# Moving the projection of the memory keys from the first block's mixer into the RWKV stage of a two-block fp32 kernel

## The chip, the cores and the metric

The kernel runs on one core of one Trainium2 chip. The metric is the device time of one execution, in microseconds (us). Three runs of the kernel before took 1595.8, 1596.73 and 1599.83 us, so its median is 1596.73 us. The engines that matter are TensorE (PE in the profile, with PEld for its weight loads), VectorE (DVE), ScalarE (ACT), GpSimd (POOL) and the DMA queue that SyncE feeds (SP).

## The reference

The input is 512 tokens of width 1024, in fp32. Two blocks follow each other.

```python
# first_block: 16 meta tokens ahead of x, then
z = u @ w_in                      # a, q, k, v, r, lr, ga, gb
p = multiscale_pool(a) @ w_pool_mix * pool_scale
y_a = p @ w_pool_out
o = gla_chunked(q, k, v, log_a)   # gated linear attention, chunks of 64
y_b = (rmsnorm(o) * silu(r)) @ w_gla_out
h = h + (sigmoid(ga) * y_a + sigmoid(gb) * y_b) @ w_out
h = h + square(relu(rmsnorm(h) @ w_ff1)) @ w_ff2
# second_block: convolution beside RWKV7, then attention to 256 memory rows, then a gated MLP
p = rms_norm(x) @ w_in_first
y = concat(conformer_conv(p), rwkv7_mix(p)) @ w_out
x = x + rms_norm(y)
kv = rms_norm(mem) @ wkv          # km = first half, vm = second half
s = (rms_norm(x) @ wq) . km;  x = x + rms_norm(softmax(s) . vm @ wo)
x = x + rms_norm(swiglu(rms_norm(x)))
```

The projection `kv` depends only on the input `mem`, so its two halves, the memory keys `km` and the memory values `vm`, can be made at any time before attention reads them.

## The kernel before

Weights stream through the core as units of at most 1 MB. A weight in fp32 is split into a high part, a rounded copy that ScalarE makes (`wh`, line 180), and a low part, the rest, that VectorE makes (`wl`, line 183); activations are split likewise. Each product is then three matmuls, high by high, high by low and low by high, all on line 171. A unit's two pieces of high part and two pieces of low part are 128x1024 each.

For the units in the list `EARLY` the low parts are made ahead, in the stage of the first MLP, stored to DRAM (`lo_scratch`), and read back by DMA when the unit comes up. For all other units VectorE makes the low part just before use.

The function `schedule()` writes one list of steps, and every engine runs its own share of that list in order. The steps of the main products stand in the order of the loops. Beside them run background generators, which put one step between two tiles, or several: `pl.rate` says how many per tile. `bg_gla` issues the gated linear attention (six levels of exponentials, products and score matmuls, then the states and norms). In the RWKV stage the order comes from the string `TURNS`: each letter advances one generator by a step (`c` and `g` the convolution on VectorE and on GpSimd, `p` the preparation of a head pair, `h` and `i` the heads of either parity, `f` the end of a head pair, `m` the memory values, `o` the output product), and a dot ends the steps of one place in the main order. In the attention stage a second string, `TURNS_2`, does the same.

In the first block the loops run: `a`, `k`, `q`, `v`, then `km` (4 units of 2 tiles, each tile 8 blocks of the inner dimension by 3 matmuls of 256 columns, so 192 matmuls), then `po` (the pool's output), `r`, `ga`, `gb`. Four pool products, `mix`, each one fp32 product of 512 columns (run as two passes), stand ahead of every second tile of `km`. The score `gla.score` of a level waits for POOL's and DVE's products of that level, these wait for ACT's exponential, and the next level's exponential waits for them. A tile of `r` is followed by a sigmoid on ACT (`ev.r`).

In the RWKV stage the four head pairs are chains of small matmuls (64x64 and 64x32) with an evaluation on VectorE or ScalarE between two of them; `vm` and the output product `wa` are the only large products that can stand between them. Memory values come as packets of six matmuls (`rows`, with `k0` and `k1`). At the end of this stage come `wb` and the attention's start: `evh.wb` adds half a tile on VectorE, `cols` sums squares on TensorE, POOL makes the root, `spread` broadcasts it on TensorE, and `xr.a` and `xr.b` normalise on VectorE. Then comes `wq`.

The lines that set the order around the change are these:

```python
EARLY = [n for n, u in enumerate(UNITS) if u[0] in ('cv', 'vm', 'wa', 'wb', 'wq') or ...]
while not has(("vm", 3, 1)):      # ahead of the convolution's spread, and of its output
e.wait_ge(("mm", "t.km", i), ("mem.rs.s",))        # ev.km on VectorE
pl.rate = 2                        # from r on: background steps for each tile
```

## Time and profile before

| what | value |
| --- | --- |
| median of three runs | 1596.73 us |
| the profiled execution | 1598.76 us, of which the span from the first to the last instruction is 1596.9 us |
| granted TensorE clock | 0.992 of full speed over the span |
| PE busy | 1554.9 us, 97% |
| DVE, ACT, POOL busy | 829.8, 648.1 and 376.8 us |
| chain that ended last | PE 88%, DVE 6%, issue 3% |

The page divides the span by engine, and follows back the chain of work that ended last. A busy PE is not a PE at its peak, since the ends of matmuls are modelled and overlap; the distance between the starts of two matmuls tells their rate. The four places that the change touches are the first block's mixer (60 to 290 us of the span), the first MLP (where the low parts of `EARLY` are made, 400 to 670 us), the RWKV stage (755 to 1060 us) and the start of attention (from 1060 us).

### The profile page before, as it was taken

How to read it: one execution, taken by the hardware profiler on the slowest of the kernel's cores; microseconds unless marked ns; L12 is line 12 of the kernel's file. 1: busy time of each engine (PE TensorE's matmuls, PEld its weight loads, DVE VectorE, ACT ScalarE, POOL GpSimd, SP SyncE). 2: the span in 40 equal slices, each digit the busy share in tenths (PEclk: the TensorE clock that was granted, in tenths of full speed). 3: DMA queues.
4: the chain of work that ended last, by engine and by line, in shares of the span. 5: the costliest groups of instructions: out<-in, count | busy, mean ns of one | idle time of the engine just before them, and what ended most of it. 6: DMA issues, size and time to landing. Idle time of an engine off the chain costs nothing.

```text
span 1596.9 us, 27596 instructions
## 1 busy us (share of the span) xinstructions
PE 1554.9 (97%) x11744; PEld 1279.7 (80%) x11744; DVE 829.8 (52%) x1290; ACT 648.1 (41%) x1019; POOL 376.8 (24%) x319
## 2 busy tenths in 40 slices
PE   8999999999999999999999988999999999999997
PEld 7887778888888888887877777779789888888877
DVE  6887523753455454545477866345427432333334
ACT  5444423443444352543465554444335322322222
POOL 0122211222011010241363251032023420330234
PEclk9999999999999999999999999999999999999999
DMA  6243212333667767634535221145122223232211
GB/s 252 84 142 113 80 54 79 111 126 134 238 245 244 256 240 264 224 108 169 199 120 185 79 105 62 56 182 187 53 80 80 81 104 106 79 106 91 94 63 70
DMA packets 49147, 213.40 MB, mean 134 GB/s; under 512 B 5248, under 2 KB 11008, under 8 KB 34048
## 3 DMA queue, kind: packets, MB, share of 16 engines
q1 hardware_dynamic: 49024, 211.63, 37.7%
q8 instruction: 93, 1.52, 0.4%
q14 instruction: 30, 0.25, 0.0%
HBM read 183.30 MB, written 28.31 MB: 133 GB/s over the span
## 4 chain that ended last, share of the span: by engine, by line
PE 88%; DVE 6%; issue 3%; ACT 1%; POOL 1%; DMA 0%; SPq 0%; POOLq 0%; DVEq 0%; ACTq 0%
PE ps L171 88%; DVE zf L183 2%; DVE zf L191 1%; DVE wl L183 1%; POOL zf L183 1%; DVE zr L191 1%; PE ps L174 1%; DVE ps L191 1%; ACT zf L177 1%; DVE zf L2513 0%; ACT zf L180 0%; ACT wh L180 0%; DMA wl<-lo_scratch 0%; ACT zr L180 0%; DMA zf<-in_xT 0%
## 5 line engine op out<-in xcount | busy, mean ns | idle before, releaser
L171 PE MATMUL ps<-zr,wh 128*128 128x512 f32 (+2 forms) x4028 | 1163.3, 375 | 9.6 <-ACT wh L180 5.7
L171 PEld LDWEIGHTS ps<-zr,wh 128*128 128x128 f32 x4028 | 722.8, 189 | 157.7 <-issue 7.3
L171 PE MATMUL ps<-zr,wl 128*128 128x512 f32 (+2 forms) x2008 | 742.7, 372 | 0.0
L183 POOL TENSOR_TENSOR zf<-zf 128x512 f32<-128x512 f32 (+1 forms) x230 | 271.2, 1186 | 705.3 <-ACT zf L177 478.6
L171 PEld LDWEIGHTS ps<-zr,wl 128*128 128x128 f32 x2008 | 377.7, 189 | 71.5
L183 DVE TENSOR_TENSOR wl<-raw,wh 128x1024 fp32r<-128x1024 f32 (+2 forms) x201 | 246.8, 1267 | 158.9 <-ACT wh L180 158.7
L180 ACT ACTIVATE wh<-raw 128x1024 fp32r<-128x1024 f32 (+2 forms) x243 | 240.5, 1038 | 154.9 <-PE ps L171 141.7
L177 ACT ACTIVATE zf<-zf 128x512 f32<-128x512 f32 (+2 forms) x232 | 128.0, 561 | 356.0 <-DVE zf L183 259.9
L183 DVE TENSOR_TENSOR zf<-ps,zf 128x512 f32<-128x512 f32 (+3 forms) x172 | 98.3, 578 | 178.7 <-PE ps L171 152.7
L171 PE MATMUL ps<-zf 64*64 64x64 f32 (+5 forms) x4024 | 150.7, 240 | 19.1 <-issue 8.7
L171 PEld LDWEIGHTS ps<-zf 64*64 64x64 f32 (+3 forms) x4024 | 113.2, 141 | 58.5 <-issue 41.2
L180 ACT ACTIVATE zr<-zf 128x512 fp32r<-128x512 f32 (+2 forms) x117 | 87.8, 777 | 152.5 <-POOL zf L183 132.0
L183 POOL TENSOR_TENSOR zr<-zf,zr 128x512 fp32r<-128x512 f32 x54 | 69.9, 1295 | 280.5 <-ACT zr L180 280.5
L180 ACT ACTIVATE zf<-ps 128x256 f32<-128x256 f32 (+2 forms) x160 | 72.3, 483 | 140.5 <-PE ps L171 132.6
L183 DVE TENSOR_TENSOR zf<-zf,ps 128x512 f32<-128x512 f32 (+2 forms) x112 | 56.5, 522 | 116.8 <-PE ps L171 116.3
L183 DVE TENSOR_TENSOR zr<-zf,zr 128x1024 fp32r<-128x1024 f32 (+2 forms) x63 | 72.1, 1146 | 59.5 <-ACT zr L180 59.3
L183 POOL TENSOR_TENSOR tn<-tn,cf_sb 128x2 f32<-128x2 f32 (+3 forms) x29 | 33.7, 1161 | 231.9 <-DVE tn L187 154.8
L191 DVE SCALAR_TENSOR_TENSOR zr<-zf,vecs_sb,zr 128x256 fp32r<-128x256 f32 (+1 forms) x72 | 49.1, 712 | 35.8 <-ACT zr L180 32.3
L180 ACT ACTIVATE zf<-zf,vecs_sb 128x512 f32<-128x512 f32 x73 | 50.5, 717 | 34.0 <-DVE zf L183 24.0
L191 DVE SCALAR_TENSOR_TENSOR ps<-zf,vecs_sb,ps 128x512 f32<-128x512 f32 (+1 forms) x93 | 61.1, 657 | 3.8 <-PE ps L171 3.1
L183 DVE TENSOR_TENSOR zf<-zf 128x512 f32<-128x512 f32 (+5 forms) x82 | 58.3, 729 | 9.2 <-ACT zf L177 8.1
L191 DVE SCALAR_TENSOR_TENSOR zf<-ps,zf 128x512 f32<-128x512 f32 x46 | 31.4, 688 | 54.6 <-PE ps L171 46.5
(91 smaller groups left out, 633.3 us busy)
## 6 DMA issues: line engine op xcount, KB each, us to landing
raw<-in_wstream SPq DMA_DIRECT2D x116, 1024.0 KB, 5.3
zf<-in_wstream SPq DMA_DIRECT2D x42, 512.0 KB, 4.9
lo_scratch<-zr SPq DMA_DIRECT2D x42, 512.0 KB, 4.8
wl<-lo_scratch SPq DMA_DIRECT2D x42, 512.0 KB, 4.1
zf<-in_xT SPq DMA_DIRECT2D x16, 256.0 KB, 3.8
raw<-in_wstream SPq DMA_DIRECT2D x4, 768.0 KB, 4.3
x_scratch<-zf SPq DMA_DIRECT2D x8, 256.0 KB, 2.1
zf<-x_scratch SPq DMA_DIRECT2D x8, 256.0 KB, 4.9
```

The lines of the kernel that those rows point to most:

```text
L171: return self.raw.matmul(out_, l, x, start=start, stop=stop)
L174: return self.raw.transpose(out_, in_, idn)
L177: return self.raw.activation(out_, in_, fn, bias=bias, scale=scale)
L180: return self.raw.activation(out_, in_, mybir.ActivationFunctionType.Copy, scale=scale)
L183: return self.raw.tensor_tensor(out_, a, b, o)
L191: return self.raw.scalar_tensor_tensor(out=out_, in0=a, scalar=s, in1=b, op0=o1, op1=o2)
```

## The change

The steps of `km` leave the first block. They become 32 packets `mk` of six matmuls in the generator of the memory values, behind `vm`, and `TURNS` is rewritten as a whole so that it has letters for them. `km` and `vm` now read the same split memory, so ScalarE's and VectorE's own copies for `km` (8 each) are dropped. The broadcast of the memory's root (`spread mem.rs`) goes along.

`km` joins the list `EARLY` in place of `wq`. Both are 4 units, so as many pieces are made ahead as before; `wq`'s eight pieces of low part are now made on VectorE in the attention stage, where `TURNS_2` has the splits of its units.

The four pool products stand ahead of the rows of the second unit of `v`. The gated linear attention gets 3, 3 and 4 steps per tile from `r` on where it had 2, with extra empty steps at its levels 4 and 5 and in its norms. The convolution's output goes to four other buffers (`CR`) and no longer waits for the last `vm`; its broadcast waits for the fourth preparation as well. The keys are stored in 8 pieces of 128 KB rather than 4 of 256 KB, and `kv_out`'s waits go away from `ev_po`.

```diff
-gcgp.gpghpchcc.c.ch.gccg.hcpg.cpgmcphc..cpph.ppgcghpcp.hg.hpcphgiicmchmmmffgpmmpcmiiccpmmiiggpmiciii
+hgpphcc.cgcgg.g.hcp.gphpchghccg.ccmggccg..cppp.pghch.h.mphccphmphmcmphcmpcimmipmmffmpmpicicmifpmimim
...
     for i in range(2):
         t("v", "w_in", 0, 8, (1024 + 256 * i,), 256, "M")
-    pair("km", "wkv_2", 0, 4)
...
         t("vm", "wkv_2", 0, 8, (1024 + 256 * i,), 256, "M")
+    pair("km", "wkv_2", 0, 4)
...
-EARLY = [n for n, u in enumerate(UNITS) if u[0] in ('cv', 'vm', 'wa', 'wb', 'wq') or ...
+EARLY = [n for n, u in enumerate(UNITS) if u[0] in ('cv', 'vm', 'km', 'wa', 'wb') or ...
...
+            for _ in range((4, 4, 5, 5, 5).count(lv)):
+                yield
             for tp in range(2):
...
             put("gla.sq", h)
             yield
+            if h:
+                yield
             pl.cols(f"gla.n{h}", "M")
...
         pl.rows(n, 4, "m")
         for i in range(4):
+            if uu == 1:
+                pl.drain(bgp)
+                pl.take("M", "in.mx", i)
+                put("mix", i)
+                pl.rel("M", "in.mx", i)
             pl.rows(n, i, "x")
...
-    pl.drain(bgp)
-    for uu in range(4):
-        n = pl.next_unit("km")
-        for j in range(2):
...
-    pl.rate = 2
-    for tag, cnt in (("r", 2), ("ga", 4), ("gb", 4)):
+    for tag, cnt, pl.rate in (("r", 2, 3), ("ga", 4, 3), ("gb", 4, 4)):
...
-        while not has(("vm", 3, 1)):
+        while not has(("vm", 3, 1), ("prep", 3)):
             yield
         pl.spread("conv.n", "M")
...
+        pl.spread("mem.rs", "M")
+        yield
+        for uu in range(4):
+            n = pl.next_unit("km", ahead=False)
+            pl.split(n + 1)
+            pl.load(n + 2)
+            yield
+            for j in range(2):
+                i = 2 * uu + j
+                pl.take("D", "t.km", i)
+                for k in range(0, 8, 2):
+                    put("mk", n, j, i, k, k + 2)
+                    if k == 6:
+                        put("ev.km", i)
+                        pl.rel("D", "t.km", i)
+                        mark("km", uu, j)
+                    yield
 
     def bg_out():
-        while not has(("conv",), ("vm", 3, 1)):
+        while not has(("conv",), ("km", 3, 1)):
...
     def conv_out(i):
-        e.wait_ge(("conv.sg", i), ("conv.x", i), ("mm", "t.vm", pl.base["vm"][3], 1))
-        e.stt(F(47 + i), ...
+        e.wait_ge(("conv.sg", i), ("conv.x", i))
+        e.stt(F(CR[i]), ...
...
     def ev_km(i):
-        e.wait_ge(("mm", "t.km", i), ("mem.rs.s",))
-        e.tt(kv_tile(i), ps("t.km", i)[:, 0:256], MR, MUL).then_inc(*e.up("t.km", i))
+        e.wait_ge(("mm", "t.km", i), ("mem.rs.s",), ("kv.out", i // 2 - 1, i % 2) if i >= 2 else ...)
+        e.tt(km_out[i % 2], ps("t.km", i)[:, 0:256], MR, MUL).then_inc(*e.up("t.km", i))
```

Three places show how the steps now stand.

The first is ScalarE's queue in the stretch where `po` ends and `r` begins. The rows `zf<-zf` are absolute values, exponentials and sigmoids (`gla.exp` and `ev.r`), `zf<-ps` is a tile of `po`, `wh<-raw` is a high part, and `ACT_TABLE_LOAD` brings the table of the function that follows. Before:

```order
L177 ACTIVATE zf<-zf 128x512 x4
L180 ACTIVATE wh<-raw 128x1024 x2
L177 ACT_TABLE_LOAD
L177 ACTIVATE zf<-zf 128x512 x2
L180 ACTIVATE wh<-raw 128x1024 x2
L177 ACTIVATE zf<-zf 128x512 x2
L177 ACT_TABLE_LOAD
L177 ACTIVATE zf<-zf 128x512
```

Now:

```order
L177 ACT_TABLE_LOAD
L177 ACTIVATE zf<-zf 128x512 x2
L177 ACT_TABLE_LOAD
L177 ACTIVATE zf<-zf 128x512 x3
L177 ACT_TABLE_LOAD
L177 ACTIVATE zf<-zf 128x512
L180 ACTIVATE wh<-raw 128x1024 x2
L177 ACTIVATE zf<-zf 128x512 x2
L177 ACT_TABLE_LOAD
L177 ACTIVATE zf<-zf 128x512 x3
L177 ACT_TABLE_LOAD
L177 ACTIVATE zf<-zf 128x512
```

The exponentials of levels 4 and 5 now stand between the sigmoids of `r`, so the tables change at each crossing; the program has 14 table loads where it had 10.

The second is TensorE's queue in the RWKV stage, ahead of `gh` of the third head pair and behind it. Rows of 64 are the heads' small matmuls, `cf_sb,tn 64x128` is a broadcast at the end of the second head pair and `zf 128x512` its gate. Before:

```order
L171 MATMUL ps<-zf 64x32 x32
L171 MATMUL ps<-cf_sb,zf 64x64 x16
L171 MATMUL ps<-zf 64x32 x16
L171 MATMUL ps<-cf_sb,zf 64x64 x16
L171 MATMUL ps<-zf 64x64 x16
L171 MATMUL ps<-zf 64x32 x32
L171 MATMUL ps<-zf 64x64 x32
L171 MATMUL ps<-cf_sb,tn 64x128 x8
L171 MATMUL ps<-zf 128x512
L171 MATMUL ps<-zf 64x64 x90
```

Now, where `zr,wh` and `zr,wl` of 128x256 are the packets `mk`:

```order
L171 MATMUL ps<-zf 64x64 x16
L171 MATMUL ps<-zf 64x32 x32
L171 MATMUL ps<-zr,wh 128x256 x2
L171 MATMUL ps<-zr,wl 128x256
L171 MATMUL ps<-zr,wh 128x256 x2
L171 MATMUL ps<-zr,wl 128x256
L171 MATMUL ps<-zf 64x32 x16
L171 MATMUL ps<-cf_sb,zf 64x64 x16
L171 MATMUL ps<-zf 64x64 x32
L171 MATMUL ps<-cf_sb,tn 64x128 x8
L171 MATMUL ps<-zf 128x512
L171 MATMUL ps<-zr,wh 128x256 x2
```

Before, nothing large stood between these small steps; now a packet of six matmuls stands after every few of them. The 32 packets stand at 21 places of the queue: 15 with one packet, one with two, five with three.

The third is VectorE's queue at the start of attention. The rows `zf8<-ps,zf` are `evh.wb`, `tn<-ps` takes the sum of squares out of PSUM, and `ps<-zf8,vecs_sb,ps` is the first `xr.a`. Before:

```order
L183 TENSOR_TENSOR zf8<-ps7,zf34 128x256
L183 TENSOR_TENSOR zf8<-ps2,zf34 128x256
L183 TENSOR_TENSOR zf8<-ps1,zf55 128x256
L187 TENSOR_SCALAR tn<-ps6 128x2
L183 TENSOR_TENSOR zf8<-ps0,zf55 128x256
L191 SCALAR_TENSOR_TENSOR ps4<-zf8,vecs_sb,ps3 128x256
```

Now:

```order
L183 TENSOR_TENSOR zf8<-ps6,zf34 128x256
L183 TENSOR_TENSOR zf8<-ps3,zf34 128x256
L183 TENSOR_TENSOR wl1<-raw1,wh1 128x1024 x2
L183 TENSOR_TENSOR zf8<-ps2,zf55 128x256
L187 TENSOR_SCALAR tn<-ps7 128x2
L183 TENSOR_TENSOR zf8<-ps5,zf55 128x256
L191 SCALAR_TENSOR_TENSOR ps0<-zf8,vecs_sb,ps4 128x256
```

Two pieces of low part of `wq`'s first unit (`wl1`) now stand between the fourth and the fifth half tile of `wb`, ahead of the sum of squares.

## Rows read from the trace of the kernel before

**Rows 1.** The page: the engines' busy time, and the chain by engine.
```profile
PE 1554.9 (97%) x11744; PEld 1279.7 (80%) x11744; DVE 829.8 (52%) x1290; ACT 648.1 (41%) x1019; POOL 376.8 (24%) x319
PE 88%; DVE 6%; issue 3%; ACT 1%; POOL 1%; DMA 0%; SPq 0%; POOLq 0%; DVEq 0%; ACTq 0%
```

**Rows 2.** Busy time by stretches; the first row names the columns.
```profile
core 0: us, PE busy (x) PEld busy (x) DVE busy (x) ACT busy (x) POOL busy (x), PEclk, DMA share, GB/s
60.00:145.00 85.00, 83.78 (x793) 72.20 (x792) 69.94 (x116) 41.20 (x62) 14.52 (x11) 1.00 0.37 125
876.00:935.00 59.00, 51.81 (x1369) 45.19 (x1362) 45.61 (x109) 33.65 (x69) 17.62 (x14) 0.97 0.27 96
935.00:970.00 35.00, 31.75 (x662) 25.94 (x660) 26.43 (x56) 17.34 (x33) 17.54 (x13) 0.95 0.19 70
970.00:1003.00 33.00, 28.19 (x995) 25.27 (x987) 19.81 (x55) 14.07 (x32) 3.93 (x4) 0.90 0.20 72
1003.00:1060.00 57.00, 56.14 (x734) 42.26 (x727) 17.81 (x45) 18.80 (x34) 3.27 (x2) 1.00 0.23 84
```

**Rows 3.** The chain of waits from 755 to 1060 us, by line.
```profile
by line: PE ps L171 83.0%; issue 4.5%; DVE zf L183 3.4%; PE ps L174 2.3%; DVE zf L191 2.2%; ACT zf L177 1.5%; DMA wl<-lo_scratch 1.3%; ACT zf L180 0.9%; DVE ps L191 0.9%; ACT L177 0.4%; DVE zf L2741 0.2%; DVE zr L183 0.2%; ACT zr L180 0.2%;
```

**Rows 4.** The chain of waits from 876 to 1003 us, by line.
```profile
by line: PE ps L171 72.7%; issue 9.5%; DVE zf L183 5.2%; PE ps L174 3.3%; DVE zf L191 2.9%; ACT zf L177 1.6%; ACT zf L180 1.4%; ACT L177 1.0%; DVE ps L191 1.0%; DVE zr L183 0.6%; ACT zr L180 0.5%; DVE zf L188 0.4%; DVEq L161 0.1%
```

**Rows 5.** TensorE in order of time: start, length, instruction, idle time ahead and releaser.
```profile
90.30 0.51 PE L171 MATMUL ps<-zr,wh 128*128 128x256 f32 x2 [0.47 <-DVE zf L187]
...
99.64 0.40 PE L171 MATMUL ps<-zr,wh 128*128 128x256 f32 x2
...
99.99 0.40 PE L171 MATMUL ps<-zr,wh 128*128 128x256 f32 x2
...
119.95 0.73 PE L171 MATMUL ps<-zr,wh 128*128 128x512 f32 x2 [0.68 <-DVE zr L191]
...
160.34 0.69 PE L171 MATMUL ps<-zf 64*64 64x64 f32 x32 [1.62 <-POOL zf L183]
```

**Rows 6.** ScalarE in order of time, at a change of table in the mixer.
```profile
82.04 0.63 ACT L177 ACTIVATE zf<-zf 128x512 f32<-128x512 f32 x1 [3.61 <-DVE zf L183]
82.69 1.28 ACT L177 ACT_TABLE_LOAD   x1
83.99 1.82 ACT L177 ACTIVATE zf<-zf 128x512 f32<-128x512 f32 x3
```

**Rows 7.** Groups by line, from 60 to 120 us, count, busy time, mean ns.
```profile
L183 DVE TENSOR_TENSOR wl<-raw,wh 128x1024 fp32r<-128x1024 f32 x12 | 14.3, 1236 | 5.1 <-ACT wh L180 5.0
L183 DVE TENSOR_TENSOR zf<-ps,zf 128x256 f32<-128x256 f32 x7 | 2.9, 418 | 0.1
```

**Rows 8.** Groups by line, from 90 to 119 us.
```profile
L180 ACT ACTIVATE wh<-raw 128x1024 fp32r<-128x1024 f32 x8 | 8.0, 1047 | 3.9 <-PE ps L171 3.9
```

**Rows 9.** TensorE in order of time, in the RWKV stage.
```profile
879.70 1.38 PE L171 MATMUL ps<-zf 64*64 64x64 f32 x39 [2.88 <-issue]
...
987.75 4.00 PE L171 MATMUL ps<-zf 64*64 64x32 f32 x91 [1.58 <-issue]
...
997.47 1.59 PE L171 MATMUL ps<-zf 64*64 64x64 f32 x94 [1.49 <-DVE zf L183]
```

**Rows 10.** The page: DMA issues, count, KB each, median us to landing.
```profile
out<-zf SPq DMA_DIRECT2D x16, 128.0 KB, 1.7
```

**Rows 11.** VectorE in order of time, at the start of attention.
```profile
1067.58 0.42 DVE L183 TENSOR_TENSOR zf<-ps,zf 128x256 f32<-128x256 f32 x1 [1.00 <-PE ps L171]
1069.07 0.16 DVE L187 TENSOR_SCALAR tn<-ps 128x2 f32<-128x2 f32 x1 [1.06 <-PE ps L171]
...
1085.76 0.16 DVE L187 TENSOR_SCALAR tn<-ps 128x2 f32<-128x2 f32 x1 [2.26 <-PE ps L171]
...
1106.62 1.89 DVE L191 SCALAR_TENSOR_TENSOR zf<-ps,zf 128x512 f32<-128x512 f32 x3 [3.75 <-ACT zf L180]
```

**Rows 12.** ScalarE and TensorE in order of time, at the same place.
```profile
1066.94 1.99 ACT L180 ACTIVATE wh<-raw 128x1024 fp32r<-128x1024 f32 x2
...
1076.81 1.87 PE L171 MATMUL ps<-cf_sb,zf 128*128 128x1 f32 x8 [2.49 <-POOL zf L183]
```

More of the change, by code:

```diff
@@ L113 @@
 UNITS = unit_list()
-EARLY = [n for n, u in enumerate(UNITS) if u[0] in ('cv', 'vm', 'wa', 'wb', 'wq') or u[0] == "p" and UNITS[n - 2][0] in ("p", "cv")]
+EARLY = [n for n, u in enumerate(UNITS) if u[0] in ('cv', 'vm', 'km', 'wa', 'wb') or u[0] == "p" and UNITS[n - 2][0] in ("p", "cv")]
 PIECES = [(n, c) for n in EARLY for c in range(2)]
@@ L522, in schedule @@
                 pl.cols("mem.rs")
-            if uu == 0 and i == 2:
-                pl.spread("mem.rs")
         mark("v", uu)
-    pl.drain(bgp)
-    for uu in range(4):
-        n = pl.next_unit("km")
-        for j in range(2):
-            if j == 0:
-                pl.take("D", "in.mx", uu)
-                put("mix", uu)
-                pl.rel("D", "in.mx", uu)
-            pl.tile(n, j, 2 * uu + j)
     for uu in range(2):
@@ L1324, in cat_hl @@
         def cat_hl(i):
-            return R(CS[i]), R(47 + i)
+            return R(CS[i]), R(CR[i])
         def prep_bufs(hp):
@@ L1500, in mm, with mk @@
                 for k in range(nk // 2) if half == 0 else range(nk // 2, nk):
-                    dense(n, j, ps(*K), k, operand(tag, i, k), 256 if tag == "km" else 512, K)
+                    dense(n, j, ps(*K), k, operand(tag, i, k), 512, K)
+            def mk(n, j, i, k0, k1):
+                K = ("t.km", i)
+                if k0 == 0:
+                    e.wait_ge(freed(*K))
+                for k in range(k0, k1):
+                    dense(n, j, ps(*K), k, operand("km", i, k), 256, K)
             def part(n, j, i, k, h):
@@ L1589, in ko @@
                         e.wait_ge(freed(*K))
-                    dense(n, j, ps(*K), k, operand(tag, i0 + j, k), 256 if tag == "km" else 512, K)
+                    dense(n, j, ps(*K), k, operand(tag, i0 + j, k), 512, K)
             def rows(n, i, name, k0=0, k1=8):
@@ L1972, in tensor @@
             run(e, {
-                "mm": mm, "idle": idle, "lr": lr, "mw": mw, "kw": kw, "kt": kt, "ko": ko, "mh": mh, "koh": koh, "rows": rows, "cols": cols, "spread": spread, "gla.gate": gla_gate,
+                "mm": mm, "idle": idle, "lr": lr, "mw": mw, "kw": kw, "kt": kt, "ko": ko, "mh": mh, "koh": koh, "mk": mk, "rows": rows, "cols": cols, "spread": spread, "gla.gate": gla_gate,
                 "gla.score": gla_score, "gla.turn": gla_turn, "gla.turnm": gla_turnm, "gla.state0": gla_state0,
@@ L2098, in ev_po @@
                 e.wait_ge(("mm", "t.po", i))
-                if i == 7:
-                    e.wait_ge(("kv.out", 1), ("kv.out", 2), ("kv.out", 3))
                 e.cp(F(43 + i), ps("t.po", i)[:, :]).then_inc(*e.up("t.po", i))
@@ L2826, in evh_wb @@
                 e.tt(half(YS[i], h), half(ps("t.wb", i), h), half(WP[i], h), ADD).then_inc(*e.up(*K))
[L2828 to L2830 removed]
             def mem_x2(k):
                 lo_scaled(("mem.x2", k), mem2_hl(k)[1], mem2_src(k), vec("mem_norm_g_2", k), mem2_hl(k)[0], "mem.h2", k)
[L2835 to L2839 removed]
             def ev_km(i):
[L2842 to L2843 removed]
+                e.wait_ge(("mm", "t.km", i), ("mem.rs.s",), ("kv.out", i // 2 - 1, i % 2) if i >= 2 else ("kv.out", 7, 1) if i == 0 else None)
+                e.tt(km_out[i % 2], ps("t.km", i)[:, 0:256], MR, MUL).then_inc(*e.up("t.km", i))
             def ev_vm(n, mt):
@@ L3148, in mem_in2 @@
                           memT[256 * j:256 * j + 256, :].rearrange("(k p) t -> p k t", p=P)).then_inc(*e.landed(f"me{j}", "mem.in2", j))
-            def kv_store(p, *last):
-                e.wait_ge(last)
-                e.dma(kvs[p * P:p * P + P, :], kv_out[p % 3]).then_inc(*e.landed(f"kvo{p % 3}", "kv.out", p))
             def ev_km(i):
-                if i % 2:
-                    kv_store(i // 2, "t.km", i)
+                p, j = i // 2, i % 2
+                e.wait_ge(("t.km", i))
+                e.dma(kvs[p * P:p * P + P, 256 * j:256 * j + 256], km_out[j]).then_inc(*e.landed(f"kvm{j}", "kv.out", p, j))
             def ev_vm(n, mt):
@@ L3164, in kvr @@
             def kvr():
-                e.wait_ge(("kv.out", 1), ("kv.out", 2), ("kv.out", 3), ("kv.out", 7, 0), ("kv.out", 7, 1), ("mm", "t.wa", 7), ("t.wb", 7))
+                e.wait_ge(("kv.out", 3, 0), ("kv.out", 3, 1), ("kv.out", 7, 0), ("kv.out", 7, 1), ("mm", "t.wa", 7), ("t.wb", 7))
                 e.dma(F(47, 2048).rearrange("p (s n) -> p s n", n=512),
```

45 lines of the change are left out of this document (15 added, 30 removed).

## The prediction

> **What bounds the kernel now.** I read the page first: TensorE is busy for 1554.9 of 1596.9 us and is 88% of the chain that ended last [rows 1]. So a change can win in two ways only: TensorE must do less, or it must wait less. This change leaves its large products as they are and moves 192 matmuls, so what counts is how much TensorE waits at the place they leave and at the place they go to. The table of stretches [rows 2] gives both. In the mixer, from 60 to 145 us, TensorE is busy for 83.78 of 85 us. In the RWKV stage from 876 to 1003 us it is busy for 51.81 + 31.75 + 28.19 = 111.75 of 127 us, at a granted clock of 0.97, 0.95 and 0.90. The chain of waits says how much of that stage is not TensorE's: over 755 to 1060 us the two TensorE entries are 85.3% [rows 3], so 14.7% of 305 us, 44.8 us, are round trips through other engines; over 876 to 1003 us they are 76.0% [rows 4], so 24% of 127 us, 30.5 us. Work taken out of the first place should come off the time whole, and in the second place there are holes for it.
>
> **The sum goes by the profiled execution**, 1598.76 us, which is 2.0 us above the median of the runs shown; the forecast is given on the median.
>
> **Out of the mixer.** The products of `km` are 64 groups of three matmuls; two such groups start at 99.64 and 99.99 us [rows 5], 0.35 us apart, so 64 x 0.35 = 22.4 us, all on TensorE's path. With them go three waits at the seams: 0.47 us ahead of the first tile, 0.68 us ahead of `po`, and 1.62 us ahead of a score of level 5 [rows 5], 2.8 us in all; the scores of levels 4 and 5 get empty steps ahead of them, over a tile's worth. What is late next is `po` itself: it needs all four pool products' results, which VectorE makes (0.68 us was that wait before), and these now have a row of `v` each in which to come. I put 1 us on that. Term: -22.4 - 2.8 + 1 = -24 us. Best end: -25; worst end: -16, since VectorE is dense here (rival 2).
>
> ScalarE's queue speaks against this. It has four more table loads, all in the tiles of `r` and `ga`, where the exponentials of levels 4 and 5 now alternate with sigmoids. A load takes 1.28 us, and the exponential starts right behind it (82.69 + 1.28 = 83.97, next start 83.99) [rows 6]: 5.1 us on ScalarE. I cost them at nothing, because half a tile of `r` is four groups of three matmuls twice as wide, 4 x 0.70 = 2.8 us, and in the new order of steps the scores of levels 4 and 5 stand five and six halves, 14 us or more, behind the exponentials they need; with that cover gone they cost 5.1 us. The Trainium skill, "ScalarE: Activation LUTs", section "What ACT_TABLE_LOAD costs", gives 1283 ns for the load and adds a drain of about 1380 ns, and its rules ask for one table's functions to be grouped before a switch, which this order undoes; by its figure the four are 10.6 us. The trace shows the load and no drain behind it.
>
> **Into the RWKV stage.** TensorE gets 22.4 us more there. ScalarE gets eight high parts at 1.047 us [rows 8], 8.4 us, VectorE eight `ev.km` at 0.418 us [rows 7], 3.3 us; ScalarE and VectorE are busy for 65.06 and 91.84 of the 127 us (summed from [rows 2]), so these have room on the whole, though not at every place. ScalarE and VectorE also lose the eight copies each for `km`, in a stage ahead of 60 us where nothing waits for them: nothing. If every packet fills a hole that exists, the stage grows by nothing, and the rest of the new order could take out more holes; if none does, by 22.4 us. A packet is 2 x 0.35 = 0.70 us. The holes that I can point at are larger: 2.88, 1.58 and 1.49 us [rows 9]. The packets stand at 21 places between the heads' small steps, and 15 of these hold one packet only, so most of a packet should go into a hole. But `vm`, which filled some of these holes, has gone ahead to earlier ones. Of the 30.5 us I let 19.5 be filled: a hole of 1.5 to 2.9 us is shortened by one packet of 0.7, and two or three packets fill it. Term: 22.4 - 19.5 = +3 us. Ends: -18 (44.8 us of round trips cut by 40) and +22.
>
> **At the start of attention.** `wq` has its eight pieces of low part made on VectorE now, at 1.236 us [rows 7], 9.9 us. The first two stand ahead of the half tile that VectorE added at 1067.58 us and of the sum of squares it read at 1069.07 [rows 11]. Their high parts start on ScalarE at 1066.94 and take 1.99 us for both [rows 12], so the second low part starts at 1068.93 and ends at 1070.2, the half tile follows, and the sum is read at 1070.6: 1.5 us late. All that hangs on that sum is late with it: POOL's root, the broadcast and the normalisation, up to TensorE's wait of 2.49 us at 1076.81 [rows 12], which stays. The second unit's 2.5 us meet a gap of 2.26 us on VectorE ahead of 1085.76, the third unit's a gap of 3.75 us ahead of 1106.62 [rows 11], the fourth stands among the scores of attention. Term: 1.5 + 0.2, rounded up to +2 us. Ends: 0 and, all eight on the path, +9.9.
>
> **At nothing.** The keys' stores are now 128 KB, and `ev.km` waits for the store two tiles back. Such a store lands in 1.7 us [rows 10], a tile is four packets of 0.70 us with the heads' steps between; if stores took twice as long they would still fit. The convolution's output no longer waits for the last `vm`; its users stand behind the last `mk` anyway. The same number of pieces is made ahead in the first MLP, so nothing changes there. SyncE's queue has the same reloads at another place.
>
> **Sum.** -24 + 3 + 2 = -19 us. 1598.76 - 19 = 1579.8; on the median 1596.73 - 19 = 1577.7, say 1578 us. Its own range is 1570 to 1586.
>
> **Rivals.**
>
> 1. *The clock comes back with the holes.* From 876 to 1003 us the clock is granted at 0.97, 0.95 and 0.90 [rows 2]. With its two levels, 2.4 and 1.2 GHz, a mean of 0.97 is 6% of the stretch at the lower one, 0.95 is 10% and 0.90 is 20%: 3.5 + 3.5 + 6.6 = 13.6 us, of which half, 6.8 us, would be given back were the clock as full as from 1003 to 1060 us, where it is 1.00. With a few holes more filled the time is 1578 - 6.8 - 5 = 1566. For it: 970 to 1003 us, where TensorE is busy least (85%), has the lowest clock. Against it: 935 to 970 us (91%) has a lower clock than 876 to 935 us (88%), so filling some holes need not bring it back, and the four chains keep their round trips. The Trainium skill, "TensorE: Matmul & The Clock Gate", Part 1, ties a drop to 1.2 GHz to TensorE's idling; by that rule the packets do more than fill time, and the trace agrees for the emptiest stretch alone.
>
> 2. *VectorE becomes the bound of the mixer.* It is busy for 69.94 of 85 us from 60 to 145 us [rows 2]. It loses eight low parts and eight `ev.km`, 9.9 + 3.3 = 13.2 us, and has 56.7 us left for a stretch that would shrink to 61: 93% busy where it was 82%. If it can't go above 82%, the stretch needs 69 us, and 8 us of the gain are lost: 1586. For it: two of the three waits of [rows 5] are on VectorE. The table loads come on top, 5 us, if they land on the path: 1591. Against it: `v` and `po` bring most of VectorE's work and TensorE waited for it for no more than 0.68 us.
>
> 3. *Packets don't fill.* The heads' round trips stay as long as they are, because a packet stands where TensorE would have gone on at once; the stage grows by 22.4 us, and the sum is -24 + 22.4 + 2 = 0: 1597. For it: the chain over 755 to 1060 us has 85% TensorE already. Against it: the holes of [rows 9] lie among just these steps.
>
> 4. *Slower: the heads' chains are the bound, and what ScalarE must do for `km` falls into them too.* ScalarE splits four units there, two pieces of 1.047 us in a row each time. An evaluation of a head that comes behind such a pair is late by 2.1 us, four times, 8.4 us, and the packets fill nothing: -24 + 22.4 + 8.4 + 2 = +9, 1606 us. It decides from the point where the stage grows by more than 27 us, that is where TensorE's added work isn't hidden at all and ScalarE's isn't either. For it: ScalarE's 1.99 us stood in the chain at 1066.94. Against it: ScalarE is busy for half of the stage only.
>
> **Chances.** Forecast 0.55; rival 1 0.15; rival 2 0.15; rival 3 0.09; rival 4 0.06. A difference under 0.3%, 4.8 us, can't be told from none here. Forecast, rivals 1 and 2 are faster: 0.85; rival 3 the same: 0.09; rival 4 slower: 0.06. The range 1563 to 1595 takes in rivals 1 and 2 whole; it leaves out rivals 3 and 4 and the far end of rival 1.
>
> **What would show it.** After the change `po` should start some 24 us earlier than 119.95, at about 95 to 97 us, right behind the last row of `v`, with waits of at most 1 us. The first score of level 5 should show no idle time above 0.5 us. The chain over the RWKV stage should have more than 90% TensorE, and the clock of its emptiest stretch should be above 0.90; the distance from the first preparation of a head pair to the end of `wb` should be within 3 us or so of what it was. VectorE should read the first sum of squares of attention behind a pair of low parts, with some 1.5 us more ahead of it than before. The forecast is wrong if `po` and `r` show waits on VectorE or ScalarE that add up to more than 5 us, or if the RWKV stage grows by more than 10 us.

## The result, and the profile after

The changed kernel takes 1594.47 us in the median, the kernel before 1599.84 us on the same chip; the ratio is 0.9961 [0.9950, 0.9972], 6.2 us less. The forecast was 1578 us, 19 us less. The direction came out, the size did not. One execution of either kernel was far longer (2530.02 and 3561.56 us) and is left out of the ratio. The profiled executions took 1598.76 and 1590.9 us, 7.9 us apart, and the account below is of these two.

The page after, as in [rows 1]:

```profile
PE 1549.7 (98%) x11744; PEld 1276.4 (80%) x11744; DVE 823.3 (52%) x1282; ACT 651.1 (41%) x1015; POOL 377.7 (24%) x319
```

TensorE has as many matmuls as before and a larger share of a shorter span. Laid over each other by landmarks (the start of a named step on TensorE in either trace), the difference is made in three places: up to the first `prep.gates` of the RWKV stage (753.7 us before, 731.3 after) 22.4 us are won; from there to the first step of `wb` (1042.8 and 1034.1) 13.7 us are lost, as the stage lasts 302.8 us instead of 289.1; at the start of attention (from there to the scores, behind which the two traces run in step: 1132.3 and 1124.4) 0.8 us are lost. Sum: -7.9.

The stretches of the kernel after, columns as in [rows 2], cut where its own head pairs begin, since it runs some 22 us earlier:

```profile
60.00:145.00 85.00, 82.67 (x694) 66.45 (x693) 63.79 (x100) 42.62 (x63) 18.26 (x13) 1.00 0.23 75
731.00:852.00 121.00, 118.14 (x1159) 92.10 (x1159) 77.62 (x136) 68.44 (x113) 53.86 (x40) 1.00 0.50 182
852.00:917.00 65.00, 61.33 (x1501) 54.58 (x1499) 47.26 (x113) 35.87 (x69) 18.20 (x14) 0.97 0.36 126
917.00:971.00 54.00, 52.51 (x1216) 45.62 (x1217) 31.84 (x79) 28.35 (x51) 17.66 (x14) 1.00 0.36 129
971.00:1007.00 36.00, 32.59 (x816) 27.38 (x809) 19.14 (x51) 14.27 (x30) 1.64 (x1) 0.95 0.31 119
1007.00:1034.00 27.00, 27.00 (x376) 20.33 (x374) 6.74 (x18) 8.11 (x15) 0.00 (x0) 1.00 0.22 79
```

The reader is to see the last row: 27 us in which TensorE is busy without a gap, where the kernel before needed 16.5 us between the same two landmarks. And the sum: over the five stretches of the stage TensorE is idle for 2.86 + 3.67 + 1.49 + 3.41 + 0 = 11.4 us. What it waited for there, total first, then count and longest; first the kernel before, from 754 to 1043 us:

```profile
PE ps L171 <- issue: 8.7, 8, 2.9
PE ps L171 <- DVE zf L183: 4.6, 6, 1.5
PE ps L171 <- DVE zf L2741: 1.6, 1, 1.6
PE ps L171 <- DVE zf L191: 1.3, 3, 0.5
PE ps L171 <- ACT zf L180: 1.1, 2, 0.8
```

and the kernel after, from 731 to 1034 us:

```profile
PE ps L171 <- issue: 7.4, 4, 2.8
PE ps L171 <- DVE zf L183: 1.9, 4, 0.8
PE ps L171 <- ACT zf L180: 0.7, 2, 0.4
PE ps L171 <- DMA wl<-lo_scratch: 0.6, 1, 0.6
PE ps L171 <- DVE zf L191: 0.5, 1, 0.5
```

With the smaller entries that are not shown, waits on another engine or a transfer fall from 10.6 to 3.9 us, the waits on "issue" from 8.7 to 7.4: 8.0 us less idle time in all. TensorE's busy time in the stage rises by 22 us. 22 - 8 is the 14 us of growth.

In the mixer `po` starts at 91.97 us now, and at 119.95 before [rows 5]; its wait for VectorE comes two blocks further on, at 94.17. Behind it stand four waits, where the kernel before had one, of 1.62 us at level 5 [rows 5]:

```profile
91.97 0.63 PE L171 MATMUL ps<-zr,wh 128*128 128x512 f32 x2
...
94.17 0.74 PE L171 MATMUL ps<-zr,wh 128*128 128x512 f32 x2 [0.64 <-DVE zr L191]
...
133.51 1.16 PE L171 MATMUL ps<-zf 64*64 64x64 f32 x64 [1.62 <-POOL zf L183]
...
146.84 1.16 PE L171 MATMUL ps<-zf 64*64 64x64 f32 x64 [0.80 <-DVE zf L183]
...
160.89 1.16 PE L171 MATMUL ps<-zf 64*64 64x64 f32 x64 [1.50 <-DVE zf L183]
...
176.30 0.63 PE L174 MATMUL ps<-cf_sb,zf 128*128 128x128 f32 x4 [1.26 <-DVE mr L183]
```

These are the scores of levels 3, 4 and 5 and the first `gla.turn`. On ScalarE, columns as in [rows 6], the added table loads stand among just these levels:

```profile
134.64 1.28 ACT L177 ACT_TABLE_LOAD   x1
135.94 1.81 ACT L177 ACTIVATE zf<-zf 128x512 f32<-128x512 f32 x3
137.77 1.28 ACT L177 ACT_TABLE_LOAD   x1
139.06 0.63 ACT L177 ACTIVATE zf<-zf 128x512 f32<-128x512 f32 x1
```

An absolute value of a level ends just ahead of the first row. Then come the load for the exponentials, three steps of the level (exponential, absolute value, exponential), the load for the sigmoids, and one sigmoid of `r`. The same stands again from 148.70 us. At level 3 no load stands ahead of the exponentials, and its score waits for GpSimd:

```profile
128.74 4.67 POOL L183 TENSOR_TENSOR zf<-zf 128x512 f32<-128x512 f32 x3 [12.71 <-ACT zf L177]
```

The first of the three is a product of `r`, which had to wait for its sigmoid; the two products of the level stand behind it.

### The profile page after: what moved, and what is told of

Same layout as the page of the kernel before. It is cut to its first block and busy times, and to the rows that moved or that the text cites. A ratio compares the mean times of both kernels' runs of the same rounds, so it can differ in the third digit from the quotient of the medians.

```text
span 1589.1 us, 27594 instructions
## 1 busy us (share of the span) xinstructions
PE 1549.7 (98%) x11744; PEld 1276.4 (80%) x11744; DVE 823.3 (52%) x1282; ACT 651.1 (41%) x1015; POOL 377.7 (24%) x319
## 5 line engine op out<-in xcount | busy, mean ns | idle before, releaser
L171 PE MATMUL ps<-zf 64*64 64x64 f32 (+5 forms) x4024 | 143.1, 235 | 11.6 <-issue 4.4
L171 PEld LDWEIGHTS ps<-zf 64*64 64x64 f32 (+3 forms) x4024 | 107.9, 138 | 47.6 <-issue 30.9
L183 DVE TENSOR_TENSOR zf<-zf 128x512 f32<-128x512 f32 (+5 forms) x82 | 61.8, 771 | 9.4 <-ACT zf L177 4.9
L191 DVE SCALAR_TENSOR_TENSOR zr<-zf,vecs_sb,zr 128x256 fp32r<-128x256 f32 (+1 forms) x64 | 44.8, 732 | 28.5 <-ACT zr L180 28.5
```

The lines of the kernel that those rows point to most:

```text
L171: return self.raw.matmul(out_, l, x, start=start, stop=stop)
L183: return self.raw.tensor_tensor(out_, a, b, o)
L191: return self.raw.scalar_tensor_tensor(out=out_, in0=a, scalar=s, in1=b, op0=o1, op1=o2)
```

## The experiments

Differences between kernels that ran on different chips are taken from their ratios to the kernel before, and 0.001 of ratio is 1.6 us. The expectations set one theory against another. The two questions were what the mixer's gain rests on, and why the RWKV stage took so little of `km` for nothing.

**What the packets cost where they are now (`mk_eighth`).** The changed kernel, of every packet row only the first block:

```diff
-                    dense(n, j, ps(*K), k, operand("km", i, k), 256, K)
+                    if k == 0:
+                        dense(n, j, ps(*K), k, operand("km", i, k), 256, K, only=True)
```

> The changed kernel with each key tile's product cut from 8 blocks of the inner dimension to the first one, so 28 of the 32 packets are empty: 168 of 192 matmuls of 256 columns go, 56 groups of three at 0.35 us, 19.6 us of TensorE work; the splits, evaluations and stores of the keys stay, the output isn't the reference's. Theory A, the holes were too few (TensorE itself was idle for 15 us from 876 to 1003 us before, and the 24% of the chain that I took for holes were latency beside which it worked): the packets lie on the path for more than half, so the time falls by 11 to 14 us against the changed kernel, to some 1580 us. Theory B, the packets are hidden and the stage grew because ScalarE's splits and VectorE's evaluations fell into the heads' chains: it falls by less than 4 us. Theory C, no packet fills anything: it falls by 19 to 20 us.

Measured: 0.9908 [0.9892, 0.9924]. With 56 of 64 groups gone, 56 x 0.35 = 19.6 us of TensorE's work, the time falls by (0.9961 - 0.9908) x 1600 = 8.5 us against the changed kernel, which lies between theories A and B. So 43% of that work came off the time and 57% did not. What takes its place is waits, from 914 to 1003 us:

```profile
PE ps L171 <- issue: 8.1, 5, 3.0
PE ps L171 <- DVE zf L183: 4.7, 6, 1.4
PE ps L171 <- DVE zf L191: 2.7, 4, 1.2
PE ps L171 <- ACT zf L180: 1.6, 2, 0.9
```

The holes of the kernel before are open again, 9 us of them on VectorE and ScalarE, where the changed kernel has 0.5 us (917 to 1007 us). The waits on "issue" are also more, 8.1 us against 4.3, so not all of the 11.1 us that did not come off are holes of the heads' chains. The packets do fill; there is only so much to fill.

**The same with ScalarE's part cut as well (`mk_light`).** On top of `mk_eighth`, the high parts of `km` cover 128 columns instead of 1024 (`b = a + 128`).

> The changed kernel with 28 of 32 packets empty, as in the run before, and ScalarE's eight high parts of the keys in the RWKV stage cut from 1024 to 128 columns (about 7 us of ScalarE work less); the output isn't the reference's. If ScalarE's splits fall into the heads' chains (rival 4 of the prediction), 3 us or more come off against that run (1587.3 us); if they stand beside, within 1.5 us.

Measured: 0.9906 [0.9888, 0.9924], no different from `mk_eighth`. With the packets all but empty, ScalarE's splits cost nothing that shows, and rival 4 gets no support.

**What `km` cost where it was (`km_eighth`).** The kernel before, with the same cut in its mixer (`if tag != "km" or k == 0`).

> The kernel before with the same 168 matmuls of the keys left out in the mixer, where they stood; the output isn't the reference's. If the mixer is bound by TensorE, as the first term of the prediction has it, the whole 19.6 us come off: 1580 us, ratio to before 0.9877. If VectorE bounds the mixer (rival 2 of the prediction), which has the same work here, 8 us of them stay: ratio 0.993. The difference between this kernel and the changed one with the same cut is what all the rest of the change is worth.

Measured: 0.9982 [0.9970, 0.9994], 2.9 us, for 19.6 us of TensorE's work. The stretch from 90 to 119 us of this kernel, columns as in [rows 2], and its TensorE in order of time:

```profile
90.00:119.00 29.00, 15.04 (x158) 10.07 (x158) 23.67 (x36) 14.42 (x20) 7.86 (x4) 0.66 0.27 93
```

```profile
97.00 2.08 PE L171 MATMUL ps<-zf 128*128 128x512 f32 x2 [4.17 <-DVE zr L191]
...
104.41 2.07 PE L171 MATMUL ps<-zf 128*128 128x512 f32 x2 [3.89 <-DVE zr L191]
...
115.55 2.08 PE L171 MATMUL ps<-zf 128*128 128x512 f32 x2 [5.49 <-DVE zr L191]
```

TensorE is busy for half the stretch and waits for VectorE ahead of three of the four pool products; VectorE is busy for 23.67 of 29 us. Taken out alone, TensorE's part of `km` wins next to nothing: VectorE was a second bound right behind TensorE, as rival 2 had it. From rival 2 a ratio of 0.993 was expected, so VectorE holds back even more than that. Part of the loss is TensorE's clock, granted at 0.66 here: a pool product takes 2.08 us behind such a wait, and 1.02 us at the full clock (88.26 us of the changed kernel).

**VectorE's part gone too (`km_none`).** `km_eighth`, with the low parts of `km` cut to 32 columns on VectorE.

> The kernel before with the keys' matmuls cut as in the run that left 24 of 192 in the mixer, and VectorE's eight low parts of the keys cut from 1024 to 32 columns too (9.9 us of VectorE work less); the output isn't the reference's. That run took only 2 us less than before: with TensorE's 19.6 us gone, TensorE waited for VectorE ahead of the pool products (4.17, 3.89 and 5.49 us). Theory V, VectorE's queue was the second bound of the mixer, right behind TensorE's: now 10 to 14 us come off. Theory G, the gated attention's chain of levels is the bound and needs its time whatever stands beside it: less than 4 us come off, and the waits stand ahead of the scores.

Measured: 0.9935 [0.9917, 0.9952], but the mixer gives little of it: `po` starts at 115.33 us (119.95 in the kernel before), still behind waits of 2.21, 3.47 and 4.04 us on VectorE, and the first `prep.gates` is 2.0 us earlier. The rest stands in the RWKV stage, 283.1 us long instead of 289.1, in which nothing was edited; its waits on "issue" are 4.6 us there instead of 8.7 (below). Against `km_eighth`, where `po` starts at 122.96, the cut of the low parts brings `po` 7.6 us forward. So the low parts were much of what VectorE was short of, but not all. In the changed kernel the pool products stand a unit of `v` earlier, and the wait ahead of `po` is 0.64 us.

**The pace of the gated linear attention (`old_pace`).** The changed kernel, with the pace of before, two steps a tile and none of the added empty steps (those in the norms are not shown):

```diff
-            for _ in range((4, 4, 5, 5, 5).count(lv)):
-                yield
...
-    for tag, cnt, pl.rate in (("r", 2, 3), ("ga", 4, 3), ("gb", 4, 4)):
+    pl.rate = 2
+    for tag, cnt in (("r", 2), ("ga", 4), ("gb", 4)):
```

> The changed kernel with the pace of the gated attention as before (2 steps for each tile, none of the added empty steps). Theory: the eight key tiles were also time in which this chain went on; without them and at the old pace its last norms no longer fit beside the tiles of gb, and the last two norms and the closing products stand bare ahead of the output product: slower than the changed kernel by 4 to 10 us. Rival: the pace is no matter, the waits only move: within 2 us.

Measured: 1.0087 [1.0070, 1.0105], slower than the kernel before, and 20 us slower than the changed one. TensorE in order of time:

```profile
150.87 0.69 PE L171 MATMUL ps<-zf 64*64 64x64 f32 x32 [1.64 <-POOL zf L183]
...
166.38 1.13 PE L171 MATMUL ps<-zf 64*64 64x64 f32 x32 [5.39 <-POOL zf L183]
...
277.68 2.05 PE L171 MATMUL ps<-cf_sb,tn 128*128 128x128 f32 x8 [1.43 <-POOL tn L183]
...
283.28 1.19 PE L171 MATMUL ps<-zr,wh 128*128 128x512 f32 x2 [3.55 <-DVE zr L183]
```

`po` starts at 93.72 us, 1.8 us later than in the changed kernel, but `go` (the row at 283.28) 16.4 us later, at 283.3 instead of 266.9. The scores of levels 4 and 5, which lost their empty steps, wait for 7.0 us, and at the end, where the last norms have no tile left to stand beside, three waits come to 6.5 us. The edits of the pace, rate and empty steps together, carry the larger part of the mixer's gain; the run does not part the two, and the prediction gave them no price. The expected loss was 4 to 10 us.

**The sigmoids of `r` (`late_sigmoid`).** The changed kernel, with the four sigmoids of `r` put together ahead of `ga`, and POOL's products with them at the fifth tile of `ga`:

```diff
+        if tag == "ga" and i == 0:
+            for q in range(4):
+                self.put("rs", q)
+        if tag == "ga" and i == 4:
+            for q in range(4):
+                self.put("rp", q)
```

> The changed kernel with the four sigmoids of r moved on ScalarE behind the last exponential of the levels (ahead of the first sigmoid of ga), and GpSimd's four products of r moved to the fifth tile of ga: 10 table loads instead of 14, and neither a sigmoid nor a product of r ahead of a level's products. If these queue entries make the waits ahead of the scores of levels 3 to 5 and of the turn (1.62 + 0.80 + 1.50 + 1.26 = 5.2 us in the changed kernel), 2 to 4 us come off, most of it at level 3 and the turn. If they are covered, as the prediction had it, and VectorE's low parts make the waits, the time stays within 1 us.

Measured: 0.9929 [0.9906, 0.9952]. Ten table loads in place of fourteen, and all three waits ahead of scores are gone; the one wait that is left of the four, on TensorE:

```profile
172.88 0.63 PE L174 MATMUL ps<-cf_sb,zf 128*128 128x128 f32 x4 [0.87 <-DVE mr L183]
```

`go` starts at 263.3 us instead of 266.7. The kernel computes the whole reference, and none that does is faster. Since 5 us is near what runs differ by, it ran once more beside the changed kernel on one chip:

> The changed kernel once more, beside the one with the late sigmoids and on the same chip, since their intervals against the kernel before touch (0.9950 to 0.9972 and 0.9906 to 0.9952). Expected 0.9961 again, within its interval. If the runs of one kernel differ more between chips than within one, it comes out otherwise and so does its neighbour.

> The kernel with the late sigmoids once more. In its trace the waits ahead of the scores of levels 3, 4 and 5 are gone and the one ahead of the turn is shorter, some 4.8 us in all, of which 3.1 us are left at the end of the mixer. Theory: it is 3 to 5 us faster than the changed kernel on the same chip. Rival: the earlier 5 us were the spread of the runs, and it is within 1.5 us.

Measured: the changed kernel 0.9962 [0.9945, 0.9978], `late_again` 0.9944 [0.9923, 0.9965]; medians 1594.25 and 1592.09 us, before 1601.21. The changed kernel's ratio is the same again. The intervals of the two overlap, so by these times alone the gain is not shown; the two pairs give 2 to 5 us, and `go` is earlier by 6.7 us in these profiles (261.7 against 268.4). The sigmoids of `r` between the levels were not free. How much of that is their table loads, how much the sigmoids themselves and GpSimd's products of `r` ahead of the levels' products, the run does not part; the wait at level 3 was GpSimd's.

**The rewritten order of the RWKV stage (`old_turns`).** The changed kernel with the letters of before, and 37 letters more for the packets, spread evenly from the second head pair to the first output product.

> The changed kernel with the order string of the RWKV stage as before, into which the steps of the key packets are put at even distances from the second head pair's inversion to the first step of the output product. If the rewritten order is what makes room for the packets, this is slower than the changed kernel by 5 to 15 us. If any even spreading does (packets find the same holes), within 4 us.

Measured: 1.0002 [0.9986, 1.0018], 6.6 us slower than the changed kernel. The new order is worth that much against this even spread, though the spread has fewer waits on "issue" (3.8 us from 731 to 1039 us, against 7.4). With that spread the whole change would have been worth nothing.

**What was pushed out (`wa_quarter`, `vm_eighth`).** The packets stand where `vm` and `wa` stood. Large matmuls by head pair, counted in the two traces by the step that they belong to:

| stretch | length before, after | large matmuls before | after |
| --- | --- | --- | --- |
| stage start to first pair | 122.0, 120.3 us | `cv`, `p` 384 | `cv`, `p` 384 |
| first to second pair | 58.9, 65.8 | `vm` 120 | `vm` 192 |
| second to third | 53.6, 53.6 | `vm` 72 | `km` 150 |
| third to fourth | 38.1, 36.2 | `wa` 60 | `km` 42, `wa` 24 |
| fourth to `wb` | 16.5, 26.9 | `wa` 36 | `wa` 72 |

The two stretches in which `km` runs did not grow. The two that took the displaced `vm` and `wa` did. To see whether that is where the time went, either was cut in the changed kernel, `wa` to one block of four and `vm` to one of eight:

```diff
-                    dense(n, j, ps(*K), k, operand(tag, i, k), 512, K)
+                    if tag != "wa" or k == 0:
+                        dense(n, j, ps(*K), k, operand(tag, i, k), 512, K, only=tag == "wa")
```

```diff
+                    if UNITS[n][0] == "vm" and k < 7:
+                        continue
```

> The changed kernel with the output product's first half (wa) cut to one of 4 blocks of the inner dimension: 72 matmuls of 512 columns, 24 groups of three at 0.70 us, 16.8 us of TensorE work, go from the stretch behind the third inversion (971 to 1034 us); the output isn't the reference's. Theory E: this product stands where TensorE is full, above all behind the fourth inversion (27 of 27 us busy), so the stretch from there to the next product shrinks from 27 us towards its 16.5 of before and 10 to 16 us come off the time. Theory A: some 57% of it is hidden, as of the keys' packets, and 7 us come off.

> The changed kernel with the memory values' product cut to one of 8 blocks of the inner dimension: 168 matmuls of 256 columns, 19.6 us of TensorE work, go from the stretch between the first and the second head pair's inversion (851.6 to 917.4 us in the changed kernel), where the new order has put them; the output isn't the reference's. Theory E, the key packets are hidden where they stand (from the second to the fourth inversion the stage takes 90 us with them and 88 to 90 without), and what grew is the stretch of the values, by 7 us, and the one of the output product, by 10: then the stretch of the values shrinks by 6 us or more, below its 58.9 us of before, and the time falls by 6 to 12 us. Theory A, holes were filled alike everywhere: it falls by 8.5 us as with the keys, but the stretch of the keys shrinks too, since the values no longer stand ahead of them.

Measured for `wa_quarter`: 0.9885 [0.9866, 0.9905], 12.2 us less than the changed kernel, for 24 groups of 0.70 us = 16.8 us of work. The last stretch is 16 us again:

```profile
1007.00:1022.90 15.90, 14.18 (x324) 10.46 (x321) 6.65 (x18) 8.40 (x15) 0.00 (x0) 1.00 0.39 141
```

Of the work cut from `wa`, 73% came off the time, of that cut from `km` 43%.

Measured for `vm_eighth`: 0.9993 [0.9981, 1.0005], 5 us slower than the changed kernel though it has 19.6 us less to do. Both theories had forecast a gain, and both were wrong. The stretch between the first two head pairs, first of `vm_eighth`, then of `after_again`:

```profile
853.60:919.40 65.80, 51.08 (x1337) 42.53 (x1336) 47.95 (x114) 35.95 (x70) 18.01 (x14) 0.79 0.35 124
```

```profile
853.70:919.90 66.20, 62.06 (x1506) 55.69 (x1504) 48.44 (x117) 36.16 (x70) 18.90 (x15) 0.97 0.37 129
```

169 matmuls fewer in the same time. TensorE waits more and is granted a lower clock, 0.79 where it had 0.97: with the two levels 2.4 and 1.2 GHz, 42% of the stretch at the lower one. What it waited for in `vm_eighth`, from 853 to 982 us:

```profile
PE ps L171 <- issue: 10.7, 6, 3.0
PE ps L171 <- DVE zf L183: 3.3, 6, 1.2
PE ps L171 <- ACT zf L180: 2.9, 2, 2.0
```

In `after_again` the same stretch has 6.2 us on "issue" and 0.5 on VectorE. So `vm` cost nothing there: without it the heads' chain takes as long, at a lower clock. The run loses its time in the next stretch:

```profile
919.40:981.40 62.00, 55.70 (x1219) 47.63 (x1218) 32.69 (x80) 29.51 (x54) 17.70 (x14) 0.94 0.35 122
```

In `after_again` it lasts 52.8 us and has no wait on "issue"; here such waits take 5.6 of the 62.0 us. The stretch behind it gives 3.2 us back. Where such waits stand shifts when instructions are cut ahead of them (last section), so the 5 us say little of what `vm` itself costs. That leaves the growth of the stretch between the first two pairs, 6.9 us, unexplained by `vm` alone: its matmuls are more, and cutting them does not bring the time back. Whether a cut that keeps the clock up would, wasn't tried. Untouched, the stretch takes 63.0 us in `mk_eighth` and 63.2 in `wa_quarter`, at a clock of 1.00, so up to 3 of the 6.9 us differ from one execution to the next.

**Packets ahead of the waits on "issue" (`packs_moved`).** `late_sigmoid` with eleven letters `m` of `TURNS` moved forward, so that more large matmuls stand ahead of three such waits.

> The kernel with the late sigmoids, with 11 packet steps of the RWKV stage moved earlier by a few steps each, so that three packets more stand in the 256 TensorE instructions ahead of each of the waits at 876 us (1.83), 920 us (1.70) and 977 us (3.10 of the changed kernel). In the kernels run so far such waits, with no releaser in the profile, stand at instruction numbers that leave the same rest, 193, when divided by 256, whatever step stands there, and never behind 256 instructions that took longer than about 5.6 us. Theory I, TensorE waits there for its next block of instructions: the three waits shrink by 2 us each at the least or vanish, the time falls by 3 to 7 us against the kernel with the late sigmoids, and what waits are left stand at that rest still. Theory D, the steps there wait for their data: the waits follow the steps (the broadcast at the end of the second head pair, the inversion of the second), and the time stays within 2 us.

Measured: 0.9929 [0.9914, 0.9943], the same as `late_sigmoid`, so the 3 to 7 us of theory I did not come. The four waits of the changed kernel on TensorE are these,

```profile
854.53 1.61 PE L171 MATMUL ps<-zf 64*64 64x64 f32 x64 [1.54 <-issue]
...
877.80 0.28 PE L171 MATMUL ps<-wh,zr 128*128 128x256 f32 x1 [1.55 <-issue]
...
920.51 0.80 PE L171 MATMUL ps<-zf 64*64 64x64 f32 x20 [1.49 <-issue]
...
976.90 0.44 PE L171 MATMUL ps<-cf_sb,tn 128*64 128x128 f32 x4 [2.83 <-issue]
```

and `packs_moved` has these:

```profile
850.73 1.61 PE L171 MATMUL ps<-zf 64*64 64x64 f32 x64 [0.71 <-issue]
...
875.64 0.57 PE L171 MATMUL ps<-zf 64*64 64x64 f32 x17 [0.95 <-issue]
...
917.37 1.32 PE L171 MATMUL ps<-zf 64*64 64x64 f32 x39 [1.35 <-issue]
...
975.21 0.38 PE L171 MATMUL ps<-zf 64*64 64x64 f32 x5 [0.97 <-issue]
...
994.26 0.27 PE L171 MATMUL ps<-cf_sb,zf 64*64 64x64 f32 x2 [1.50 <-issue]
```

With large matmuls ahead of it the longest (2.83 us in the changed kernel, 3.1 in `late_sigmoid`) shrinks to 0.97 us, and a new one of 1.50 us comes where packets were taken away. The sum falls, from 8.5 us in `late_sigmoid` to 5.5, while waits on other engines rise from 4.2 to 5.4; the stage is no shorter (306.2 us against 303.6).

## Why the prediction was right or wrong

**The step that failed: "Of the 30.5 us I let 19.5 be filled."** The 30.5 us were the part of the chain of waits that is not TensorE's [rows 4]. While the chain runs through VectorE, TensorE may well be at work on something else, so this is no measure of its idle time. [Rows 2] had the bound: 127 - 111.75 = 15.25 us of idle time between 876 and 1003 us. And the view of waits, which the prediction did not read for this stretch, halves it again: from 876 to 1043 us the waits on other engines come to 7.2 us, the rest is "issue". After the change 1.0 us of them are left (852 to 1034 us). So the packets filled 6 of 7 us in the heads' stretch, where the prediction had 19.5 of 30.5. The term was +3; the stage grew by 13.7, and by the prediction's own mark, more than 10 us, the forecast was wrong. This one term makes 10.7 of the 11.1 us by which the sum missed the two profiled executions.

**The two largest holes that it pointed at were not fillable in general.** Of [rows 9], 2.88 and 1.58 us are "<-issue". Such waits stand in the changed kernel too, at other steps, 7.4 us in all, where there were 8.7.

**"But `vm`, which filled some of these holes, has gone ahead to earlier ones"** was seen and not followed up. The room was taken already: 36 matmuls of `wa`, 8.4 us, went from between the heads to the end of the stage, where TensorE has no gap, and that stretch grew by 10.4 us. `wa_quarter` shows that this work lies on the path. The 6.9 us between the first two pairs are not settled.

**The mixer, -24, measured -22.4,** was near in part by luck, with errors on both sides. `po` is 28.0 us earlier, not 24; 2.3 us of that are 128 small matmuls of scores (two groups of 1.16 us) that now run behind it. The one price put on `po`, 1 us, measured 0.64. But of the waits of 2.8 us that were to go, the one at level 5 stayed (1.50 us), and with the new ones at levels 3 and 4 and at `gla.turn` it makes 5.2 us. "I cost them at nothing", of the four table loads, is at least doubtful: with the sigmoids out of the way `late_sigmoid` loses the three waits ahead of scores and wins 2 to 5 us, but GpSimd's products moved with them. The cover was counted in tiles of TensorE, yet a level is a round trip through ScalarE, POOL and VectorE, whose queues run in order, and the steps of `r` stood in each one. The Trainium skill, "ScalarE: Activation LUTs", section "What ACT_TABLE_LOAD costs", spoke for a price here. The trace bears out the load it gives (1.28 us at 134.64) and shows no drain: the next exponential starts 20 ns behind the load's end, at 135.94.

**Rival 2** holds for the kernel before with `km` cut out (`km_eighth`), not for the changed one, where pool products and pace were moved as well: there VectorE is busy for 63.79 of the 85 us from 60 to 145 us, and `po` waits 0.64 us for it. The prediction took the work's length for the gain. The figure came out, its reason is not enough: by `old_pace` 20 us hang on edits of the pace, which had no term in the sum.

**Rival 1's** mechanism is there in part. From 876 to 1043 us before, the granted clock is 0.96, 8% at the lower level, 13 us, of which half is lost; from 852 to 1034 us after it is 0.98, 4%, 7 us. Some 3 us came back, inside the busy time above.

**Rival 3** (the stage grows by all 22.4 us) falls by `mk_eighth`, since most of the packets' work is hidden, and **rival 4** by the stage's growth of 13.7 us and by `mk_light`. The result, -6.2 us, lies between the forecast and rival 3, about two thirds of the way to it.

**The start of attention, +2,** measured +0.8, on another path than the one forecast. The low parts stand where the prediction put them, and the first broadcast waits 2.83 us where it waited 0.91. But the next wait, 2.49 us, of which the prediction said that it stays, is 0.99 us, and TensorE makes the delay good ahead of the scores; the 0.8 us are lost at the scores themselves, and no run shows why. **At nothing** (stores, convolution, first MLP): no wait shows at these places. That the chain of the RWKV stage would have over 90% TensorE could not be read, as the chain of the changed kernel is not followed back that far (29% TensorE, all of it late); busy time and waits took its place.

## What to carry to other kernels

Work that is to fill holes is sized by the bottleneck engine's own waits in that stretch, split by what ended them, and not by the share that the other engines have of the chain. Whatever stood in those holes before has to go somewhere: follow the displaced work to where it lands. And a large product taken out of a dense stage wins its length only if the engine right behind is relieved and the chains beside it are paced anew; price those edits too.

## What the runs showed of the hardware

TensorE's waits on "issue" are tied to a place in its instruction stream. Counting its weight loads, matmuls and semaphore instructions from the start of the trace, each of these in the RWKV stage that reaches 0.9 us stands at a number that leaves 193 when divided by 256, whatever step is there: in the kernel before at 10945 (3.10 us between two starts), 12993 (1.53), 14529 (0.99) and 16065 (1.80); in the changed kernel at 10433 (1.76), 11713 (1.83), 13505 (1.70) and 16065 (3.10), 8.4 us in all. In all fourteen traces the 256 instructions ahead of such a wait took 2.4 to 5.6 us, and two waits on "issue" of 0.99 us, in `mk_eighth` and `vm_eighth`, stand at another number. Few of the quick groups end in a wait, 4 of the 16 of at most 5.3 us in this stage of the changed kernel, and the waits differ between executions of one program: at 11713 it is 1.83 us in one and 3.48 in the other (`after_again`). In `packs_moved` the 256 ahead of 11713 took 4.9 us instead of 2.6, and the wait there is 1.17 us instead of 2.93 in `late_sigmoid`. That instructions come late is inferred from this; no record shows it. The Trainium skill, "Runtime: NRT & Kernel Launch", section "Instruction fetch mechanics", says that instructions are refilled in blocks of 256 and that a boundary's cost is mostly hidden. The period agrees; among dense small matmuls it was not hidden here. Since the boundary moves with every instruction added ahead of it, part of any difference in this stage can be that: `km_none`, with nothing edited there, has 4.6 us of "issue" instead of 8.7, and in `vm_eighth` the waits at these numbers come to 13.5 us, against 8.2 in `after_again`, about as much more as that run is slower.

Filler can pay for itself in clock. Without `vm` the stretch of `vm_eighth` is as long as with it, at 0.79 in place of 0.97.

VectorE's low parts, 1.236 us each in [rows 7], took 1.86 us each while GpSimd's products ran beside them. VectorE's row of the changed kernel, and GpSimd's:

```profile
140.68 3.72 DVE L183 TENSOR_TENSOR wl<-raw,wh 128x1024 fp32r<-128x1024 f32 x2 [1.77 <-ACT wh L180]
```

```profile
139.77 5.77 POOL L183 TENSOR_TENSOR zf<-zf 128x512 f32<-128x512 f32 x3 [6.36 <-ACT zf L177]
```

GpSimd's three products take 5.77 us here, 1.92 in the mean, and about 1.3 us each elsewhere (2.55 for two at 127.34 in `late_sigmoid`): both engines were slower, at the place where the scores waited.
